# A 31-tap depthwise convolution recast from diagonal matrices to banded matrices over 8 token phases, in a layer of recurrence, convolution, attention and FFN

**Profiler page.** How to read it: one execution, slowest core, us unless ns; L and a number is a source line. 1 busy time by engine, 2 the same in 40 slices (tenths; PEclk the granted TensorE clock), 3 DMA queues, 4 the chain that set the end, 5 groups by cost and what they waited for, 6 DMA issues and landing times.

```text
span 1500.2 us, 24419 instructions; the slowest of 8 cores (1496.4 to 1500.2 us)
## 1 busy us (share of the span) xinstructions
PE 1294.4 (86%) x7756; PEld 718.0 (48%) x7756; DVE 912.5 (61%) x1635; ACT 656.6 (44%) x1073; POOL 259.6 (17%) x454
## 2 busy tenths in 40 slices
PE   2988889787887299998699968999999999999884
PEld 1544444344443155554456545545555555555452
DVE  2457678775555644454466665766666666666665
ACT  0577786654555232232445443333333333333432
POOL 4222246532220700000100002001010010100111
PEclk7989998999999599999899999999999999999997
DMA  7767731201100291005300005005023050500025
GB/s 111 108 88 113 112 59 24 39 8 24 24 1 1 61 249 29 1 5 81 57 2 1 1 1 78 7 1 85 1 34 51 1 85 1 85 1 1 34 57 135
DMA packets 36683, 69.70 MB, mean 46 GB/s; under 512 B 1616, under 2 KB 27344, under 8 KB 34384
## 3 DMA queue, kind: packets, MB, share of 16 engines
q0 software_dynamic: 30416, 51.19, 22.8%
q1 hardware_dynamic: 6144, 16.95, 4.0%
HBM read 110.93 MB, written 8.39 MB: 80 GB/s over the span
## 4 chain that ended last, share of the span: by engine, by line
PE 64%; DVE 14%; issue 9%; ACT 9%; POOL 2%; DMA 1%; DVEq 1%; ACTq 0%; POOLq 0%
PE ps L220 56%; PE ps L395 2%; DVE R L1493 2%; ACT R L1446 1%; DVE R L1496 1%; DVE WS L622 1%; DVE X L608 1%; PE ps L1009 1%; DMA WS<-w_in 1%; DVE R L1506 1%; ACT R L1452 1%; PE ps L457 1%; PE ps L406 1%; ACT WS L1175 1%; DVE X L1521 1%
## 5 line engine op out<-in xcount | busy, mean ns | idle before, releaser
L220 PE MATMUL ps<-R,WS 128*128 128x410 bf16 (+2 forms) x3584 | 684.2, 345 | 68.6 <-DVE X L1514 14.3
L220 PEld LDWEIGHTS ps<-R,WS 128*128 128x128 bf16 x3584 | 346.7, 99 | 373.5 <-issue 119.2
L220 PE MATMUL ps<-WS 128*128 128x410 bf16 x1388 | 254.2, 339 | 23.2 <-DVE WS L925 23.1
L220 PEld LDWEIGHTS ps<-WS 128*128 128x128 bf16 x1388 | 136.2, 98 | 132.4 <-issue 27.5
L1443 ACT ACTIVATE R<-ps 128x410 f32<-128x410 f32 x120 | 61.4, 512 | 297.6 <-PE ps L220 297.6
L1493 DVE SCALAR_TENSOR_TENSOR R<-R,pvs 128x410 f32<-128x410 f32 x120 | 77.4, 645 | 158.0 <-ACT R L1446 149.3
L1514 DVE TENSOR_TENSOR X<-ps,X 128x410 f32<-128x410 f32 x240 | 129.0, 576 | 2.6 <-PE ps L220 1.2
L220 PE MATMUL ps<-R 128*128 128x512 bf16 (+3 forms) x424 | 106.4, 368 | 8.6 <-DVE R L1283 4.5
L1323 POOL COPY R<-R 128x2 f32<-128x2 f32 x96 | 22.4, 233 | 395.5 <-ACT R L1443 395.5
L1496 DVE SCALAR_TENSOR_TENSOR R<-R,pvs 128x410 f32<-128x410 f32 x120 | 77.5, 646 | 13.2 <-DVE R L1493 0.9
L513 ACT ACTIVATE X<-ps,sm 128x512 f32<-128x512 f32 (+2 forms) x68 | 44.8, 659 | 91.1 <-PE ps L457 90.4
(11 more groups left out here) (185 smaller groups left out, 1561.4 us busy)
## 6 DMA issues: line engine op xcount, KB each, us to landing
WS<-w_up POOLq DMA_DIRECT2D x24, 512.0 KB, 11.9
X<-xor SPq DMA_DIRECT2D x5, 1640.0 KB, 23.4
R<-xpt POOLq DMA_DIRECT2D x8, 1024.0 KB, 10.6
y<-X SPq DMA_DIRECT2D x8, 820.0 KB, 6.2
WS<-w_down POOLq DMA_DIRECT2D x6, 1024.0 KB, 20.7
WS<-w_in POOLq DMA_DIRECT2D x8, 512.0 KB, 14.6
xsreg<-xpt POOLq DMA_DIRECT2D x4, 1024.0 KB, 10.6
WS<-w_kv POOLq DMA_DIRECT2D x8, 512.0 KB, 14.7
```

The lines of the kernel that those rows point to most:

```text
L220: ins = h.matmul(out, l, r, start=(i == 0), stop=(i == len(pairs) - 1))
```

**Timings so far.**

| | before |
| --- | --- |
| time, median of 3 runs (lowest) | 1504.56 us (1504.53 us) |
| profiled execution | 1501.77 us, span 1500.2 us on its slowest core |
| TensorE matmul, weight load | 1294.4 us (86%), 718.0 us (48%) |
| VectorE, ScalarE, GpSimd | 912.5 us (61%), 656.6 us (44%), 259.6 us (17%) |
| chain that ended last | PE 64%, DVE 14%, issue 9%, ACT 9% |
| TensorE busy in 500 to 550, 550 to 600, 600 to 650, 650 to 700, 700 to 750 us | 28.5, 50.0, 50.0, 46.2, 37.4 us |
| granted clock in the same stretches | 0.76, 1.00, 1.00, 1.00, 0.83 |

**Computes.**

```python
def rms_norm(x, g): return x * lax.rsqrt(jnp.mean(x * x, -1, keepdims=True) + EPS) * g

def layer_norm(x, g, b):
    mu = jnp.mean(x, -1, keepdims=True); xc = x - mu
    return xc * lax.rsqrt(jnp.mean(xc * xc, -1, keepdims=True) + EPS) * g + b

h = rms_norm(x, mix_norm_g)                     # x (2, 8192, 1024)
z = h @ w_in                                    # 1024 -> 2048
lru_x, lru_gate, conf_a, conf_b = jnp.split(z, 4, axis=-1)
lru_x = causal_dwconv(lru_x, lru_conv_w, lru_conv_b)           # 4 taps
y_lru = rg_lru(lru_x, ...) * jax.nn.gelu(lru_gate, approximate=True)
c = conf_a * jax.nn.sigmoid(conf_b)                            # (2, 8192, 512)
c = causal_dwconv(c, conf_conv_w, conf_conv_b)                 # 31 taps, depthwise
c = jax.nn.silu(layer_norm(c, conf_ln_g, conf_ln_b))
x = x + jnp.concatenate([y_lru, c], axis=-1) @ w_out           # 1024 -> 1024
x = x + cross_attention(rms_norm(x), rms_norm(mem))            # 4 heads, 256 memory tokens
g, u = jnp.split(rms_norm(x) @ w_up, 2, axis=-1)               # 3072 each
x = x + (jax.nn.gelu(causal_dwconv(g, ffn_conv_w, ffn_conv_b), approximate=True) * u) @ w_down
return rms_norm(x, final_norm_g)
```

**Patch.** The convolution input is written by token phase: token 8a+q goes to `cinS[:, j, q, a]`. 64 DMAs from SBUF to SBUF on the SyncE queue then lay it out as `cinP`, with 16 channels x 8 phases on the partitions and 32 channel groups beside each other. Per group of 16 channels, 31 taps become 5 banded 128x128 matrices (one for each shift by 8 tokens), each applied to 130 or 127 columns, in two halves of the tokens. The 32 x 5 matrices are made by VectorE (13 ops) and GpSimd (19 ops) in the first stage, from packed taps times a 16x16 identity. VectorE evacuates PSUM. Mean and variance come from matmuls with a block matrix of ones that sums the channels of one phase, over all 32 groups. Subtraction, scaling and SiLU work in that layout, one half of the tokens after the other, and 128 DMAs of SyncE bring the result back to channels on partitions (`mixC`). The multiplication by `w_out` begins when 64 of them have landed, its third chunk when all have. In the last two own tiles the recurrence has two sets of buffers in place of three; the residual x is loaded in other pieces by GpSimd's queue, and `w_o` ahead of the first FFN weights.

```diff
+        cinS = WS2[:, 0:4 * 8 * 260].rearrange("p (j q n) -> p j q n", j=4, q=8)
+        cinP = WS0[:, 0:32 * 262].rearrange("p (i n) -> p i n", i=32)
+        mixC = WS0[:, 0:4 * 8 * 258].rearrange("p (j q n) -> p j q n", j=4, q=8)
...
+        T5 = [t.rearrange("p (m n) -> p m n", m=5) for t in TW]
+        HS = [(0, 130), (130, 257)]
...
+        cv4 = lambda b, o, n: cvR[:, 4 * b:4 * b + 4, o:o + n] if b < 5 else cvW[:, 4 * b - 20:4 * b - 16, o:o + n]
...
+        mx4 = lambda b, o, n: cvRb[:, 4 * b:4 * b + 4, 2 * o:2 * o + n] if b < 5 else cvWb[:, 4 * b - 20:4 * b - 16, 2 * o:2 * o + n]
...
+        WS_ = [0, 52, 104, 155, 206, 257]
...
+
+                c0 = 24 if o == 0 else 0
+                s0 = 52 * o - 3 + c0 // 8
+                h.tensor_tensor(out=mixL[:, j, :, s0:52 * o + 49],
+                                in0=gsb[:, j, c0:W].rearrange("p (a q) -> p q a", q=8),
+                                in1=hb[:, c0:W].rearrange("p (a q) -> p q a", q=8), op=ALU.mult).then_inc(mixl_done, 1)
 
...
-                    oc0 = 416 * (t - NPT)
-                    h.scalar_tensor_tensor(out=cinb[:, j, 30 + oc0:30 + oc0 + W], in0=tgb[:, 0:W], scalar=1.0,
-                                           in1=zbank(u)[:, 0:W], op0=ALU.add, op1=ALU.mult).then_inc(cin_done, 1)
+                    s0 = 52 * (t - NPT)
+                    h.scalar_tensor_tensor(out=cinS[:, j, :, s0:s0 + 52],
+                                           in0=tgb[:, 0:W].rearrange("p (a q) -> p q a", q=8), scalar=1.0,
+                                           in1=zbank(u)[:, 0:W].rearrange("p (a q) -> p q a", q=8),
+                                           op0=ALU.add, op1=ALU.mult).then_inc(cin_done, 1)
                 for s in SCN.get(n, []):
                     dve_scan(h, s)
+                for i in TD.get(n, []):
+                    if i == 19:
+                        h.wait_ge(z_mm, ZU_END[14])
+                        h.wait_ge(d_v, 32)
+                    if i == 24:
+                        h.wait_ge(z_mm, ZU_END[15])
+                    if i == 30:
+                        h.wait_ge(z_mm, len(ZU))
+                    spread(h, i, dve_tw)
...
+        TP = list(range(19))
+        TD = {62 + i: [19 + i] for i in range(5)}
+        TD.update({67 + i: [24 + i] for i in range(6)})
+        TD[73] = [30, 31]
+
+        def spread(h, i, done):
+
+            v = VW[i // 16][:, 40 * (i % 16):40 * (i % 16 + 1)].rearrange("p (m q o) -> p (m q) o", m=5, o=1)
+            h.tensor_tensor(out=TW[i].rearrange("p (m c) -> p m c", c=16), in0=v.broadcast_to([128, 40, 16]),
+                            in1=m16.rearrange("p (o c) -> p o c", o=1).broadcast_to([128, 40, 16]),
+                            op=ALU.mult).then_inc(done, 1)
+
...
+                if n >= 54:
+                    if n == 54:
+
+                        h.wait_ge(scan_done, 48)
+                        h.wait_ge(d_v, 32)
+                    for i in TP[2 * (n - 54):2 * (n - 53)]:
+                        spread(h, i, pool_tw)
...
             h.wait_ge(cin_done, 20)
-            h.wait_ge(mixl_done, 20)
-            for c in range(NC):
-                h.dma_start(out=xrb[c], in_=xor_[c]).then_inc(d_xr[c], 16)
+            h.wait_ge(z_mm, len(ZU))
+            for g in range(8):
+                for q in range(8):
+                    h.dma_start(out=cinP[16 * q:16 * q + 16, 4 * g:4 * g + 4, 2:262],
+                                in_=cinS[16 * g:16 * g + 16, :, q, :]).then_inc(d_ci[g // 2], 16)
+
+            h.wait_ge(cv_mm, 64)
+            for hf, (o, e) in enumerate(HS):
+                for g in range(8):
+                    h.wait_ge(mixc_done, 32 * hf + 4 * g + 4)
+                    for q in range(8):
+                        h.dma_start(out=mixC[16 * g:16 * g + 16, :, q, o:e],
+                                    in_=mx4(g, o, e - o)[16 * q:16 * q + 16, :, :]).then_inc(d_mc[hf], 16)
+
+        def load_xr(h, c):
+            a, b = 8 * WS_[c], 8 * WS_[c + 1]
+            h.dma_start(out=XR[:, 0:6, a:b], in_=xrd[:, 0:6, a:b]).then_inc(d_xr[c], 16)
...
 
         def pool_mix(h):
             h.wait_ge(z_mm, len(ZU))
-            h.wait_ge(c_mm, len(CU))
-            for (j, k) in dg_pool:
-                h.tensor_scalar(out=DIAG[:, k * 4 + j, :], in0=identf[:], scalar1=P("ccw", k * 4 + j), scalar2=0.5,
-                                op0=ALU.mult, op1=ALU.mult).then_inc(pool_dg, 1)
+            h.memset(cinP[:, :, 0:2], 0.0).then_inc(pad_done, 1)
             h.wait_ge(mixl_done, 20)
-            h.wait_ge(cin_done, 20)
-            for k in range(8):
+            h.wait_ge(scan_done, N)
+            load_xr(h, 0)
+            for k in range(7):
                 h.dma_start(out=WOUT[:, k, :], in_=w_out[k * 128:(k + 1) * 128, :]).then_inc(d_wout, 16)
+            load_xr(h, 1)
+
+            h.wait_ge(cv_mm, 64)
+            h.dma_start(out=XR[:, 6:8, :], in_=xrd[:, 6:8, :]).then_inc(d_xr67, 16)
+            h.dma_start(out=WOUT[:, 7, :], in_=w_out[7 * 128:8 * 128, :]).then_inc(d_wout, 16)
+            load_xr(h, 2)
+            h.wait_ge(st_mm, 16)
             for k in range(8):
                 h.dma_start(out=WQ[k], in_=w_q[k * 128:(k + 1) * 128, :]).then_inc(d_wq, 16)
-            pool_ffn_load(h, 0)
+            load_xr(h, 3)
+            load_xr(h, 4)
             h.wait_ge(xadd1, 40)
             load_w(h, WO, w_o, 1024, 0, d_wo)
-
-        def pe_conv31(h, c):
+            pool_ffn_load(h, 0)
+
+        def pe_conv(h, B):
+            hf, b = B // 8, B % 8
+            o, e = HS[hf]
+            if hf == 0:
+                if b % 2 == 0:
+                    h.wait_ge(d_ci[b // 2], 256)
+                h.wait_ge(pool_tw, sum(1 for i in TP if i < 4 * b + 4))
+                h.wait_ge(dve_tw, sum(1 for i in range(4 * b + 4) if i not in TP))
             for j in range(4):
-                if c == 0:
...
+                i = 4 * b + j
+                if B > 0:
+                    h.wait_ge(ev_done, 4 * (B - 1) + j + 1)
+                mm_group(h, PS[j][:, 0:e - o], [(T5[i][:, m, :], cinP[:, i, o + m + 1:e + m + 1]) for m in range(5)]
+                         ).then_inc(cv_mm, 1)
+
+        def pe_stats(h, B):
+            hf, b = B // 8, B % 8
+            n = HS[hf][1] - HS[hf][0]
+            if B == 8:
+                h.wait_ge(mean_done, 1)
+                h.wait_ge(var_done, 1)
+            h.wait_ge(cvb_done, B + 1)
+            h.wait_ge(sqb_done, B + 1)
+            for r, (bank, src) in enumerate(((4, cvb), (5, sqb))):
+                for j in range(4):
+                    ins = h.matmul(PS[bank][:, 0:n], ones_s[:], src[B % 2][:, n * j:n * (j + 1)],
+                                   start=(b == 0 and j == 0), stop=(b == 7 and j == 3))
+            ins.then_inc(st_mm, 1)
+
+        def pe_wout(h, c):
+            if c == 0:
+                h.wait_ge(d_wout, 128)
+                h.wait_ge(mixl_done, 20)
+                h.wait_ge(d_mc[0], 1024)
+            if c == 2:
+                h.wait_ge(d_mc[1], 1024)
+            s0, s1 = WS_[c], WS_[c + 1]
+            for nb in range(8):
+                u = au_of["w", c, nb]
+                au_wait(h, u)
+                pairs = [(WOUT[:, k, nb * 128:(nb + 1) * 128], mixL[:, k, :, s0:s1]) for k in range(4)]
+                pairs += [(WOUT[:, 4 + k, nb * 128:(nb + 1) * 128], mixC[:, k, :, s0:s1]) for k in range(4)]
+                mm_group(h, abank(u)[:, 0:8 * (s1 - s0)].rearrange("p (q a) -> p q a", q=8), pairs).then_inc(ab_mm, 1)
 
         def pe_mix(h):
             h.wait_ge(cin_done, 20)
             h.wait_ge(p_done, N)
             h.wait_ge(tr_done, N)
+            h.wait_ge(ti_done, N)
             h.wait_ge(rsb_done, NT + 1)
             h.wait_ge(gc_done, 20)
-            pe_conv31(h, 0)
+            h.wait_ge(pad_done, 1)
+            for B in range(16):
+                pe_conv(h, B)
+                if B >= 2:
+                    pe_stats(h, B - 2)
+            pe_stats(h, 14)
+            pe_stats(h, 15)
             for c in range(NC):
-                h.wait_ge(cvb_done, 4 * c + 4)
...
                 if c == NC - 1:
-                    h.wait_ge(mean_done, NC)
+                    h.wait_ge(mean_done, 2)
                     pe_sq4(h, ("a", 0))
                     h.wait_ge(wqg_done, 8)
                     for d in range(8):
                         pe_q(h, 0, d)
-                h.wait_ge(mixc_done, 4 * c + 4)
...
+                pe_wout(h, c)
+
+        def act_sums(h, B):
+
+            hf, b = B // 8, B % 8
+            o, e = HS[hf]
+            n = e - o
+            h.wait_ge(ev_done, 4 * B + 4)
+            if B >= 2:
+                h.wait_ge(st_mm, B - 1)
+            for dst, fn, done in ((cvb, AF.Copy, cvb_done), (sqb, AF.Square, sqb_done)):
+                h.activation(out=dst[B % 2][:, 0:4 * n].rearrange("p (i n) -> p i n", i=4), in_=cv4(b, o, n),
+                             func=fn).then_inc(done, 1)
+
+        def act_std(h, hf):
```

(195 more changed lines are left out.)

102 lines of the change are left out of this document (19 added, 83 removed).

**Outcome.** Run time went up by 2.4%.

| | before | after |
| --- | --- | --- |
| time | 1501.6 to 1504.6 us | 1538.64 and 1540.62 us |
| ratio to before, 95% interval | | 1.024 (1.0208 to 1.0271): slower |
| profiled execution, span | 1501.77 us, 1500.2 us | 1540.62 us, 1539.1 us |
| TensorE matmul, VectorE, GpSimd busy | 1294.4, 912.5, 259.6 us | 1227.1, 925.8, 273.4 us |
| chain that ended last | PE 64%, DVE 14%, ACT 9% | PE 54%, DVE 14%, ACT 8%, SPq 9% |

TensorE is busy 67 us less, and the kernel is 2.4% slower.

The account below looks back on a forecast made before the run. TensorE was taken to bound the kernel in the mix stage. First queries ending near 660 us instead of 714 us save 54 us, less 8 us set aside: 1504.6 - 46 = 1458 us, 1425 to 1505 us in 8 of 10 cases.

Parts of the forecast that it names:

- the work that leaves TensorE: Mix stage: 110.4 us of diagonal matmuls give way to 18 to 22 us of banded ones, up to 90 us less.
- The prices of the serial steps: Mix stage after the convolution: VectorE operations of about 0.7 us, 11 us a half; SiLU on ScalarE about 10 us a half.
- the price of a small DMA: SyncE's queue in the mix stage: each small layout DMA was taken to cost 0.4 to 0.5 us.
- the 29 us of the forecast: Start of the mix stage: the 64 DMAs in were to take from 497 us to about 526 us.
- the 8 us set aside: Taken off the 54 us saving for operations added to the recurrence and for transfers that collide with weight loads.
- The strongest way to a slower kernel: SyncE's queue: 192 small DMAs at 1.0 us each, last half near 705 us, kernel 1543 us; slower by over 2% 0.12.

**Why the prediction was wrong.**

The forecast was 1458 us, 46 us faster; the changed kernel takes 1538.6 to 1540.6 us, 2.4% slower (ratio 1.024, 1.0208 to 1.0271).

**Main cause.** Two prices of the new layout outweigh what TensorE saves. (1) One queue, SyncE's, issues 192 small DMAs within SBUF one after another: 64 that lay out the convolution input (the way in) before the convolution can end, and 128 that bring the result back to channels on partitions (the way back) before the last three chunks of `w_out` can start. At 0.74 to 0.76 us each they take 48.7 us and 94.2 us, 143 us in all, and the chain of waits puts 132 us of them on the path. Shown by two kernels that move half of the bytes: in half as many DMAs it takes 1489.7 us, in as many DMAs as before 1540.4 us (median). With all of them, but half issued by GpSimd, it took 1498.2 and 1502.0 us. (2) The first stage, the input products and the recurrence, ends 30 us later (526.7 against 496.9 us). With the 32 operations that build the banded matrices cut to 1/40 of their size 18 us came back (1521.6 us), with VectorE's operands read in order of address as well another 8.5 us (1513.7 us).

**Right: the work that leaves TensorE.** The forecast priced the convolution by banded matrices at 18 to 22 us where the diagonal ones took 110.4 us. It measured 26.4 us: matmuls with 127 or 130 columns take 26.4/320 = 0.083 us each, 0.056 us by proportion, and a part of them ran at a granted clock of 0.66 (550 to 581 us). The saving is 84 us, and real: it is why the mix stage, with 143 us of issuing, is only 8 us longer than before (526.7 to 752.0 = 225.3 us against 496.9 to 713.8 = 216.9 us). TensorE's whole busy time fell by only 67 us: the matmuls for mean and variance take 13.2 us in place of 7.8 us, and the same products with `w_out` 75.8 us in place of 58.1 us, at a granted clock of 0.70 to 0.91 where it was 0.94 to 1.00. The prices of the serial steps were near too: a subtraction or scaling takes 0.67 to 0.70 us (0.7 us forecast), SiLU 12.5 us a half (10 us).

**Wrong: the price of a small DMA.** The forecast took 0.4 to 0.5 us for one, between 0.39 us (a small parameter load) and 0.70 us (five large loads). Those rows show loads from memory, and none was an SBUF to SBUF copy on 16 partitions. The median issue of such a copy is 0.586 us, and from one issue to the next it is 0.65 us in a quiet stretch (15.70/24 from 681 us), up to 0.93 us where weight and x loads run as well (37.22/40 from 602.6 us).

- The forecast had the convolution end 48 us after the start of the way in, and it ended 70 us after (526.7 to 597 us): 22 us. Not all of it is the DMAs' price. When two queues issued them the way in took only 21.7 us, less than the 29 us of the forecast, and the convolution still ended 53.5 us after the start (528.8 to 582.3 us). VectorE, which has to empty PSUM, is busy with the end of the recurrence until 549 us, 22 us after the start, and TensorE waits for it. So about 17 us are the price of the DMAs and about 5 us this wait, which the forecast left out (an estimate from these two runs).
- It had the last half back 65 us after the convolution and it was 101 us (597 to 698 us): 36 us, since the 128 DMAs took 94.2 us where 58 us were reckoned.
- From there to the last product with `w_out`, queries included, it took 54 us where 50 us were forecast, in part at the lower granted clock of a TensorE that had done nothing from 603 to 640 us (0.50 there, 0.91 from 698 to 753 us).

Together 62 us, some 53 us of them the price of a DMA. The wait for VectorE in the changed kernel (start us, us, engine, line; L1042 empties PSUM):

```profile
549.71 4.34 PE L246 MATMUL ps<-WS,X 128*128 128x130 bf16 x40 [8.64 <-DVE R L1042]
```

**Wrong: nothing set aside for VectorE's path in the first stage.** The forecast gave 8 us to all operations added to the recurrence and all collisions; 30 us were lost. The end of that stage is paced, tile by tile, by VectorE and TensorE waiting for each other, so what is added there to VectorE shows in the time. Waits of the changed kernel from 400 to 530 us (engine, line, for whom: us in total, times, longest):

```profile
PE ps L246 <- DVE WS L745: 15.3, 3, 9.3
DVE WS L720 <- PE ps L246: 13.5, 7, 2.7
DVE WS L745 <- PE ps L246: 13.0, 7, 2.8
```

Three things are added. First, strided operands: the convolution input and the recurrence's product read fp32 with a step of 32 bytes, and 0.59 us becomes 0.91 us, 8 times per tile. Second, matrix-making operations of 0.82 us on VectorE, 8 of its 13 before the way in starts. Third, GpSimd's 19 hold VectorE up. The other two together are worth the 18 us above, the first another 8.5 us once those are small; no run parts the second from the third. Timeline of GpSimd and of VectorE in the changed kernel (start us, us, engine, line, operation):

```profile
418.19 2.48 POOL L782 TENSOR_TENSOR X<-R 128x640 bf16<-128x640 bf16 x2
```

```profile
417.92 0.91 DVE L720 SCALAR_TENSOR_TENSOR WS<-WS,ps 128x416 bf16<-128x416 f32 x1 [1.82 <-PE ps L246]
418.74 2.39 DVE L639 TENSOR_TENSOR X<-X 128x416 f32<-128x416 f32 x1
421.37 1.08 DVE L653 TENSOR_TENSOR_SCAN WS<-X,WS 128x416 f32<-128x416 f32 x1 [0.24 <-DVE X L639]
```

The same operation with GpSimd's ones cut small:

```profile
415.90 0.58 DVE L639 TENSOR_TENSOR X<-X 128x416 f32<-128x416 f32 x1
```

VectorE's multiplication of two SBUF operands takes 2.39 us in place of 0.58 us, and ends 0.46 us after GpSimd's two operations. The operation before it, with one operand in PSUM, isn't lengthened. The Trainium skill, SBUF — State Buffer, SBUF: two separate sides, states that a VectorE operation with two SBUF inputs and a GpSimd operation that reads SBUF lock one port pair against each other: the one that starts first has it for its whole length, and the other is blocked. This trace agrees; it shows besides that VectorE stayed blocked through the second of the two GpSimd operations, which began at 419.42 us.

**The sum.** 30 us in the first stage and 62 us in the mix stage, less the 8 us set aside, are 84 us; the forecast missed by about 82 us.

**The strongest way to a slower kernel that it named** came true in kind: each small DMA costs 1.0 us in SyncE's queue, the way back lands near 705 us, and the kernel takes 1543 us (to slower by over 2% it gave a chance of 0.12). The last half landed at 698 us. That its time lies 3 us from the measured one is in part luck: a DMA cost 0.74 to 0.76 us and not 1.0 us, and the other 30 us came from the first stage.

What stays open: why a DMA of 16 partitions within SBUF takes 0.586 us to issue and a store of 820 KB 0.372 us; whether the loads are what slows the issuing from 0.65 to 0.93 us; how the 18 us divide between VectorE's own operations and GpSimd's; and the last 3 us of the first stage, for which the two sets of recurrence buffers weren't undone alone.

**What to carry to other kernels.**

- Price a layout change by DMAs as number of DMAs times the time of one issue on its queue, from a row of the same kind of DMA if there is one, and with a wide range if there isn't; if that sum is longer than the compute time it replaces, use fewer, larger DMAs or a second queue. Here a DMA with half of the rows took as long to issue, and a second queue took 40 us off the kernel. A queue that issues without a pause while the DMA engines are 13% busy is the sign of it.
- Work that leaves the busiest engine also uncovers what it hid: the old convolution hid layer norm and loads, the new one left TensorE idle behind a serial chain, and 84 us less convolution became 8 us more in the stage.
- Work that "fits in the idle time" of VectorE or GpSimd in a stage that hands results back and forth still costs: both its own length and, for GpSimd's, the time for which VectorE's operations with two SBUF operands are held up (0.58 us became 2.39 us).

**What the runs showed of the hardware that was not expected.**

- Issue time of a small SBUF to SBUF DMA on SyncE's queue doesn't depend on its size: median 0.586 us for 32.5 KB with 64 rows, 0.593 us with half of the rows. GpSimd's queue took 0.514 us for such a DMA.
- Issuing was slower where another queue was loading: 0.93 us for each of 40 DMAs with the DMA engines 93% busy, 0.65 us for each of 24 with them 13% busy. That the loads cause it wasn't tested.
- A VectorE operation whose two fp32 operands are read with a step of 32 bytes took 0.91 us in place of 0.59 us for 416 columns; adding to x, read and written with that step, 0.90 to 0.91 us for 408 to 416 columns in place of 0.58 us for 410 in order.
